# Keeping the residual rows of tiles 0 to 3 on chip during the experts, with 20 weight slots in place of 22

### Which function is being tuned?

```python
def hier_moe(h, w_rg, b_rg, w_re, b_re, w_gate, w_up, w_down):
    ...
    for g in range(N_GROUPS):
        a = jnp.einsum('nd,edf->nef', x, w_gate[g])
        u = jnp.einsum('nd,edf->nef', x, w_up[g])
        hh = jax.nn.silu(a) * u * gate[:, g, :, None].astype(x.dtype)
        y = y + jnp.einsum('nef,efd->nd', hh, w_down[g])
    return y.reshape(b_, t, d)
...
    for i in range(DEPTH):
        hp_n = rms_norm(hp, norm_mix[i])
        ...
        hp = hp + yp
        hp = hp + hier_moe(rms_norm(hp, norm_ffn[i]), ...)
    y_prompt = rms_norm(hp, norm_final)
```

### What does the change do?

H1 and H0 are taken out of the ring, so it has 20 slots and no weight is put into `hid`; the four reads of 512 KB per layer that restored `hid` go, and with them the waits that counted them. The place of the overfull block moves from behind expert 22 to behind expert 20, so that the three slots that the stream leaves out are R4, R5 and S0 again.

```diff
-OV_AFTER = 22
+OV_AFTER = 20
...
-MOE_SLOTS = [["N0", "N1", "F5", "F6", "R4", "R5", "S0", "F0", "F1", "F2", "F3", "F4", "W0", "H1", "R0", "R1", "R2", "R3", "X0", "X1", "M", "H0"]] * 2
+MOE_SLOTS = [["N0", "N1", "F5", "F6", "R4", "R5", "S0", "F0", "F1", "F2", "F3", "F4", "W0", "R0", "R1", "R2", "R3", "X0", "X1", "M"]] * 2
...
     def slot(name):
-        if name[0] == "H":
-            i = 2 * int(name[1])
-            return hid[:, i:i + 2, :].rearrange("p a b -> p (a b)")
         return part(slot_at[name], SLOT)
...
-        if name == "H1":
-            done = 1 + max(LATE.index(2), LATE.index(3))
-            return [(y_flip, NT * (2 * layer + 1) + done), (sumsq, NT * (2 * layer + 1) + done), (y_out[0], 16 * 2 * (layer + 1))]
-        if name == "H0":
-            return [(y_flip, NT * (2 * layer + 2)), (sumsq, NT * (2 * layer + 2)), (y_out[1], 16 * 3 * (layer + 1))]
         return None
...
-            for name in ("H1", "H0"):
-                sp.wait_ge(*last_use([key for key, at in MOE_LOADS[layer] if at == name][-1]))
-                for t in (2 * int(name[1]), 2 * int(name[1]) + 1):
-                    sp.dma_start(hid[:, t, :], hn_dram[COL[t]:COL[t] + P, :]).then_inc(tile_in[t], 16)
-
...
             if layer:
-                for i in SUM_PE:
-                    sp.wait_ge(tile_in[TILES[4][i]], 64)
+                sp.wait_ge(hid_attn, OUT_BASE[2])
                 sp.sem_inc(prepared, 1)
...
-            dve.wait_ge(tile_in[t], 16 * (layer + 2) if t == 4 else 16 + 32 * (layer + 1))
+            dve.wait_ge(tile_in[t], 16 * (layer + 2))
...
-        pe.wait_ge(tile_in[0], 48)
+        pe.wait_ge(tile_in[0], 32)
...
-            pe.wait_ge(tile_in[t], 80)
+            pe.wait_ge(tile_in[t], 48)
```

More of the change, by code:

```diff
@@ L374, in program @@
     ps = ctx.enter_context(nc.psum_tensor("ps", [P, 8, 512], F32))
-    w_ready = {name: sem(f"w_ready_{name}") for name in [*slot_at, "H0", "H1"]}
+    w_ready = {name: sem(f"w_ready_{name}") for name in slot_at}
     passed = sem("passed")
```

### What does the profiler show before the change?

One profiled execution on the slowest core, in us unless ns is written; L12 is line 12 of the kernel. 1 busy time (PEld: TensorE's weight loads), 2 busy tenths in 40 slices (PEclk: granted clock), 3 DMA queues, 4 the chain that ended last, 5 costly groups with the idle time before them and its releaser, 6 DMA issues.

```text
span 1115.7 us, 17652 instructions
## 1 busy us (share of the span) xinstructions
PE 1035.8 (93%) x6738; PEld 735.7 (66%) x6738; DVE 424.4 (38%) x1382; ACT 224.4 (20%) x703; POOL 257.1 (23%) x417
## 2 busy tenths in 40 slices
PE   7999999999999998879999899999998999998984
PEld 6777777885555555568767687677887555554542
DVE  1234454443333332243253433534465233432225
ACT  4334443011000000022122322333221000000002
POOL 3612332001222221124121222212211122221213
PEclk9999999999999998999999999999999999999998
DMA  9413040768999999986311302128067999999996
GB/s 313 122 50 114 1 189 25 283 239 335 418 417 416 418 419 419 414 294 205 121 52 34 129 31 95 47 72 348 6 245 242 402 419 419 418 415 420 418 416 273
DMA packets 73335, 282.15 MB, mean 253 GB/s; under 512 B 10410, under 2 KB 37114, under 8 KB 47200
## 3 DMA queue, kind: packets, MB, share of 16 engines
q1 hardware_dynamic: 58768, 249.31, 56.9%
q0 software_dynamic: 14480, 31.65, 8.1%
HBM read 268.66 MB, written 28.70 MB: 267 GB/s over the span
## 4 chain that ended last, share of the span: by engine, by line
PE 80%; DMA 11%; DVE 3%; issue 2%; ACT 2%; POOL 1%; SPq 0%; DVEq 0%; POOLq 0%; ACTq 0%
PE ps L1844 22%; PE ps L2148 17%; PE ps L1836 11%; PE ps L2160 9%; DMA area<-in_w_up 8%; PE ps L2133 3%; PE ps L2380 2%; PE ps L1816 2%; DMA area<-y_scratch 2%; PE ps L2155 2%; PE ps L1907 1%; PE ps L2029 1%; PE ps L2346 1%; PE ps L2044 1%; PE ps L2059 1%
## 5 line engine op out<-in xcount | busy, mean ns | idle before, releaser
L1844 PE MATMUL ps<-area 128*128 128x256 f32 x1152 | 266.3, 384 | 5.1 <-ACT area L921 2.5
L2148 PE MATMUL ps<-area 128*64 128x256 f32 x976 | 228.2, 388 | 15.9 <-DMA area<-in_w_up 11.9
L1844 PEld LDWEIGHTS ps<-area 128*128 128x128 f32 x1152 | 214.2, 191 | 35.6 <-issue 4.5
L2149 PE MATMUL ps<-area 128*64 128x256 f32 x944 | 221.1, 388 | 0.0
L2148 PEld LDWEIGHTS ps<-area 128*64 128x64 f32 x976 | 131.3, 139 | 81.2 <-issue 18.2
L710 POOL DMA_INDIRECT y_scratch<-area,idx_i x64 | 63.8, 997 | 332.9 <-DVE area L1522 287.0
L2149 PEld LDWEIGHTS ps<-area 128*64 128x64 f32 x944 | 127.0, 139 | 0.0
L1836 PE MATMUL ps<-area 128*128 128x272 f32 x512 | 123.2, 395 | 0.0
L2160 PE MATMUL ps<-area 128*64 128x512 f32 x236 | 114.1, 606 | 4.8 <-issue 4.0
L1507 DVE SCALAR_TENSOR_TENSOR area<-ps,area 64x256 f32<-64x256 f32 x64 | 31.4, 490 | 220.6 <-ACT area L1016 220.5
L2161 PE MATMUL ps<-area 128*64 128x512 f32 x236 | 114.1, 606 | 0.0
(11 more groups left out here) (253 smaller groups left out, 1215.2 us busy)
## 6 DMA issues: line engine op xcount, KB each, us to landing
area<-in_w_gate SPq DMA_DIRECT2D x61, 1024.0 KB, 24.3
area<-in_w_up SPq DMA_DIRECT2D x59, 1024.0 KB, 21.0
area<-in_w_down SPq DMA_DIRECT2D x59, 1024.0 KB, 27.5
area<-in_w_b_qkv SPq DMA_DIRECT2D x12, 1024.0 KB, 8.4
area<-y_scratch SPq DMA_DIRECT2D x8, 1024.0 KB, 10.0
area<-in_w_a_qkv SPq DMA_DIRECT2D x6, 1024.0 KB, 13.0
hid<-in_w_down SPq DMA_DIRECT2D x6, 1024.0 KB, 21.7
hid<-in_w_up SPq DMA_DIRECT2D x6, 1024.0 KB, 28.0
```

Source lines behind the costliest of these rows:

```text
L1844: ins = nc.tensor.matmul(ps[:r, bank, at_col:at_col + F], x[:, k, COL[t]:COL[t] + r], w[:, k, :], start=k == k0, stop=k == k1 - 1)
L2148: nc.tensor.matmul(ps[0:CAP, bank, 0:F], x[:, k, :], wg[:, k, :], start=k == 0, stop=k == KD - 1)
L2149: ins = nc.tensor.matmul(ps[CAP:P, bank, 0:F], x[:, k, :], wu[:, k, :], start=k == 0, stop=k == KD - 1)
```

### How long did it take before?

| | before |
|---|---|
| time, median of 3 runs (lowest to highest) | 1117.58 us (1115.08 to 1120.63) |
| span of the profiled execution | 1115.7 us |
| TensorE matmul busy | 1035.8 us, 93% |
| VectorE / ScalarE / GpSimd busy | 38% / 20% / 23% |
| moved by DMA | 282.15 MB |
| expert weights, loads of 1024 KB by SyncE's queue, median to landing | gate 24.3, up 21.0, down 27.5 us |
| chain that ended last, largest shares | TensorE 80%, DMA 11% |

### What happened to the run time?

Slower: a run takes 0.98% more time than it did.

| | before | after |
|---|---|---|
| time, median (lowest to highest), same chip | 1117.26 us (1115.08 to 1120.63) | 1129.95 us (1127.47 to 1131.59) |
| ratio, 95% interval | | 1.0098 (1.0078 to 1.0119): slower by 8.7 to 13.3 us |
| span of the profiled execution | 1115.7 us | 1126.9 us |
| moved by DMA | 282.15 MB | 277.95 MB |
| TensorE's waits for up weights, both layers | 11.9 us in 7 waits | 22.6 us in 12 waits |

A forecast was written before the change was run, and what follows sets the result against it. The prediction took DMA to bound both expert stages: 1117.6 us plus 10.0 us for two lost slots in two layers, with read-back about nothing and block 0, sums to 1127.6 us. It predicted 1127.5 us, range 1122 to 1133.

The forecast's parts named there:

- DMA sets when a stage ends: Both expert stages: TensorE takes 6.3 us an expert, its weights 7.5 us at best, so DMA sets the end.
- Each lost slot costs the time of its 1 MiB in each layer: Expert stages: two slots fewer make later weights land 5.0 us later per layer, 10.0 us in two layers.
- From the first release of a slot on, the DMA is full in both kernels: From the first expert's release of a slot (262.83 us before), DMA runs full at 418 GB/s in both kernels.
- The read-back of the residual rows: Behind each layer's last weight, under the last expert's arithmetic: removing its 2.10 MB a layer gives about nothing.
- The overfull block's place: Expert stages: its arithmetic and three weights stay, two experts earlier, ahead of the same last weight: 0.
- The rival: End of each stage: read-back shares engines with last weights and scatters; removal saves 5.0 us a layer, 1107.6 us; faster: 0.07.

### Why was the prediction right?

The main cause: the kernel keeps two weight slots fewer, so 2 MiB of weights that came before the first expert let go of a slot now come after, and in both expert stages the DMA engines are full soon after that and stay so. Each stage therefore ends later by about the time of 2 MiB, 5.0 us at 418 GB/s: the stages grew from 214.9 to 220.3 us and from 221.9 to 226.7 us, 10.2 of the 11.2 us between the two profiled executions.

- **DMA sets when a stage ends, though TensorE is called 99% busy in it.** The prediction read this from the pace (6.3 us an expert on TensorE, at least 7.5 us for its weights) and from the last expert's weight in the chain. It held: with 1.835 MB less to load per layer and all arithmetic done, the 20-slot kernel took 1118.25 us, where it takes 1129.95 us on that chip with all its loads and the overfull block behind expert 22, and the stages were 4.8 and 4.6 us shorter than in the changed kernel. What TensorE itself waited is no measure of it: its waits for up weights grew by 9.8 us in the first stage and 0.8 us in the second. The rate in the full stretch is 415 to 418 GB/s at a DMA share of 1.01 to 1.02. The Trainium skill, page "HBM Reference", section "Specifications (TRN2)", gives about 425 GB/s for a core streaming alone, bounded by its 16 DMA engines; the trace agrees to within about 2%.
- **Each lost slot costs the time of its 1 MiB in each layer, 2.5 us.** Two slots were forecast at 10.0 us in the two layers. Stages measured: 5.4 + 4.8 = 10.2 us. The medians differ by 12.7 us; by the ratio of 1.0098 the change costs 10.9 us, with an interval of 8.7 to 13.3. Taking two more slots out cost 9.1 us more; over the four slots the kernel lost 2.4 us for each slot and layer.
- **From the first release of a slot on, the DMA is full in both kernels.** This step was a little off: the changed kernel's engines were full some microseconds later. Between 250 and 270 us the share was 0.73 after and 0.84 before, and from 270 us on both were at 1.01. The 2.0 MB that are missing at 270 us had gone missing on both sides of the opening gather (about 0.9 MB from 200 to 250 us, 1.1 MB from 250 to 270 us).
- **The read-back of the residual rows was worth about nothing.** It stood in the queue behind the last weight. Without it in the second layer the kernel before took 1118.97 against 1118.59 us; put back into the changed kernel, it left the stages at 220.2 and 227.2 us. The Trainium skill, page "DMA: Bandwidth & Descriptors", section "Queues, rings and completion order", says that each DMA engine consumes a ring's descriptors in ring order; the trace agrees in so far as the last up weight of the first layer lands no later in the changed kernel with 2 MiB of read-back put back behind it (472.5 us) than without (473.1 us).
- **The overfull block's place is worth nothing.** With 20 slots and the block behind expert 22 the ratio to the kernel before was 1.0105, with the block behind expert 20 it was 1.0098.
- **The rival, a read-back on the path whose removal would make the kernel faster (1107.6 us), did not happen.** The kernel before without the read-back in both layers did take 1109.5 us, but it changed the routing, and with it dropped a block of three weights.

What stays open is the 2.5 us between the forecast and the median, inside the interval. The profiled executions show 0.4 us between the stages and 0.8 us behind the second; neither was looked into by a run. Open too is why taking out 1.835 MB a layer gave 2.9 us more than the time of its bytes, and why the changed kernel with the read-back put back had a median of 1126.5 us, below the changed kernel's, though its stages are as long.

### What carries over to other kernels?

Where a stream of weights feeds a faster engine out of a lead, a buffer that is filled before the stage is worth its bytes at the DMA's full rate, once per stage, even if the engine waits only late in the stage. Bytes that are saved behind the last load, under work that goes on anyway, were worth about nothing here, so compare places in the queue and not totals. Compare the ends of the stages too, and not the faster engine's waits, which also change with its own speed. And before a run that leaves out the restoring of data is read as a price, look whether the data steer anything: here they changed the routing.

### What did the runs show of the hardware that was not expected?

TensorE's granted clock did not fall where it waited most often. Windows of 8 us of the kernel before:

```profile
416.00:424.00 8.00, 5.33 (x32) 3.22 (x30) 1.48 (x3) 0.00 (x0) 2.04 (x2) 0.79 1.02 422
...
472.00:480.00 8.00, 3.92 (x18) 1.14 (x14) 2.07 (x4) 0.40 (x1) 1.97 (x2) 1.00 0.51 202
```

and of the kernel after:

```profile
400.00:408.00 8.00, 4.78 (x38) 2.83 (x34) 2.07 (x4) 0.47 (x1) 2.62 (x3) 1.00 1.02 421
...
416.00:424.00 8.00, 5.77 (x42) 3.66 (x42) 2.07 (x4) 0.47 (x1) 1.01 (x1) 1.00 1.01 422
...
472.00:480.00 8.00, 6.62 (x40) 4.38 (x40) 0.60 (x2) 0.47 (x1) 0.98 (x1) 0.79 0.39 156
```

Before, the window from 416 us holds one wait of 2.67 us for a weight; the gate and up matmuls behind it took 0.63 us each, those ahead of it 0.38 us, and the window's mean granted clock is 0.79, between the two levels of 2.4 and 1.2 GHz. The window from 472 us, with 3.92 us of matmuls, was granted the full clock. After, TensorE waited more often (nine waits for up weights in this stage, four before): the window from 400 us holds a wait of 3.2 us, yet it and the one from 416 us, with 4.78 and 5.77 us of matmuls, were granted the full clock, and the drop to 0.79 came in the window behind the last weight. From the last up weight to the last scatter the first layer took 484.75 - 473.13 = 11.6 us there, against 477.90 - 467.98 = 9.9 us before. Over the whole section between the stages the difference is only 0.4 us, so this is little of the result; what the clock follows here was not tried.
